# Reordered beginning, earlier scan terms and a reworked end of the expert stage in a two-layer diffusion trunk

## The edit

There are three parts. At the beginning, 12 identity products (`heat`) and the transposes of the parameters go ahead of the first modulation block, blocks 1 and 3 go between the first chunks of the projection rather than together ahead of its fourth, and their sums go into the middle of the third chunk. In the scan, the terms `off` of tile 1, direction 1, are formed and taken ahead of the outputs of step 3 instead of behind them. At the end of the expert stage, the first choice of tile 0 is weighted on ACT and added on DVE instead of by a diagonal product on PE; one of DVE's two last residual additions moves to POOL; the transposes for the next mixer get banks of their own; and two semaphores of the router become one.

```diff
--- before.py
+++ after.py
@@ -103,7 +103,8 @@
 ADA_BANK = 7
 STATE_AFTER = {-1: 0, 0: 1, 1: 2, 2: 3}
 FILL_BANK = (ADA_BANK, ADA_BANK - 1)
-OFF_AFTER = {1: (1, 0), 3: (1, 1), 5: (2, 0), 6: (2, 1)}
+OFF_AFTER = {1: (1, 0), 5: (2, 0), 6: (2, 1)}
+OFF_AHEAD = {3: (1, 1)}
 
 
 HY_FILTERS = [(s, x, t) for s in range(2) for x in range(2) for t in range(s + 1)]
@@ -135,11 +136,12 @@
         job(("xn", which, t, 1), "dve" + early, None, own[1])
 
     job(("cond",), "act")
+    job(("warm0",), "none", None, 6)
+    for i in range(5):
+        job(("par", i), "act")
     for g in range(2):
         job(("adaw", 0, g), "none", ("ada", 0, g), ADA_BANK)
         if g == 0:
-            for i in range(5):
-                job(("par", i), "act")
             for t in range(NT):
                 job(("xn", "mix0", t, 0), "first")
         job(("adaw", 0, g + 2), "act", ("ada", 0, g + 2), ADA_BANK)
@@ -174,6 +176,9 @@
             t, q = QUADS[step]
             if q == 3 and t + 1 < NT:
                 job(("cb", t + 1), "dve")
+            if step in OFF_AHEAD:
+                for g in range(2):
+                    job(("off", *OFF_AHEAD[step], g), "dve")
             job(("y", t, q), "dve")
         if step in STATE_AFTER:
             i = STATE_AFTER[step]
@@ -280,9 +285,9 @@
     moe(0)
     spread(0)
     for t in range(NT):
-        scaled("mix1", t)
+        scaled("mix1", t, own=((0, 1), (5, 6), (3, 4))[t])
     for c in range(4):
-        job(("lat", c) if c < 3 else ("kr",), "act", ("od", 3) if c == 3 else None)
+        job(("lat", c) if c < 3 else ("kr",), "act", ("od", 3) if c == 3 else None, (0, 1, 2, 7)[c])
     for c in range(8):
         job(("qk", c), "act", ("od", c // 4) if c % 4 == 3 else None)
         if c == 0:
@@ -981,6 +986,12 @@
                 took(pe, "xn", which, t, 1)
 
 
+            def heat(ps, n):
+
+                for i in range(n):
+                    last = mm(ps[:, 0:2 * P], ident, cst[:, 0:2 * P], True, True)
+                return last
+
             def first_ada_block(b, j):
                 ps = open_bank("adaw", 0, b)
                 arrived(("ada", 0, b))
@@ -1006,9 +1017,9 @@
                     last = tr(ps[:, cols(c)], xn["mix0"][:, t, cols(4 * h + c)])
                 last.then_inc(done, 1)
 
-            def first_x(c, h):
+            def first_x(c, h, part=range(4)):
                 w = block_view(("xbc", 0))
-                for k in range(4 * h, 4 * h + 4):
+                for k in (4 * h + i for i in part):
                     if c == 0:
                         first_taken(pe, h, k % 4)
                     last = mm(bank("xbc", c)[:, 0:T], w[:, k, c * P:(c + 1) * P], hT[:, k, :], k == 0, k == KD - 1)
@@ -1018,8 +1029,7 @@
             pe.wait_ge(S("cond_in"), 16 * 2)
             ps = open_bank("cond")
             tr(ps[:, 0:2 * KD], prow[0:2 * KD, 0, :]).then_inc(done, 1)
-            pe.wait_ge(S("silc"), 1)
-            first_ada_block(0, 0)
+            heat(open_bank("warm0"), 12).then_inc(done, 1)
             pe.wait_ge(S("rows_in"), 16 * (sum(len(t) for t in ROWS) - 2))
             for i in range(4):
                 ps = open_bank("par", i)
@@ -1027,6 +1037,8 @@
             ps = open_bank("par", 4)
             pe.wait_ge(S("d8"), 1)
             tr(ps[:, 0:KD], d8[0:KD, :]).then_inc(done, 1)
+            pe.wait_ge(S("silc"), 1)
+            first_ada_block(0, 0)
             for t in range(NT):
                 first_scaled(t, 0)
             first_ada_block(2, 1)
@@ -1036,12 +1048,16 @@
                 first_scaled(t, 1)
             pe.wait_ge(S("first_x_in"), 16)
             for c in range(4):
-                if c == 3:
-                    first_ada_block(1, 0)
-                    first_ada_block(3, 1)
                 took(pe, *PLAN[PRIOR[JOB[("xbc", c)]]][0])
-                first_x(c, 0)
-            first_ada_sums(1)
+                if c < 2:
+                    first_x(c, 0)
+                    first_ada_block(1 + 2 * c, c)
+                elif c == 2:
+                    first_x(c, 0, range(2))
+                    first_ada_sums(1)
+                    first_x(c, 0, range(2, 4))
+                else:
+                    first_x(c, 0)
             arrived(("xbc", 0))
             for c in range(4):
                 open_bank("xbc", c)
@@ -1182,6 +1198,8 @@
                     t, q = QUADS[step]
                     if q == 3 and t + 1 < NT:
                         chunk_scores(t + 1)
+                    if step in OFF_AHEAD:
+                        state_terms(*OFF_AHEAD[step])
                     outputs(step, t, q)
                 if step in STATE_AFTER:
                     chunk_state(STATE_AFTER[step])
@@ -1378,12 +1396,6 @@
                     last = mm(ps[:, 0:NG + E], hT[:, k, cols(t)], wr[:, k, :], k == 0, k == KD - 1)
                 last.then_inc(done, 1)
 
-            def heat(ps, n):
-
-                for i in range(n):
-                    last = mm(ps[:, 0:2 * P], ident, cst[:, 0:2 * P], True, True)
-                return last
-
             def by_token(l, t):
                 mixer_input("ffn%d" % l, t)
                 for h in range(2):
@@ -1537,12 +1549,13 @@
                 for t in range(NT):
                     for h in range(2):
                         ps = open_bank("last", l, t, h)
-                        pe.wait_ge(S("yg0%d" % h if t == 0 else "yg%d" % t), 16 * (l + 1))
-                        if t == 1:
-                            pe.wait_ge(s[("d_act", "d_dve")[h]], 2 * r)
-                        mm(ps[:, :], diag0[:, t, :], yg[t][:, 0, wide(h)], True, False)
+                        if t:
+                            pe.wait_ge(S("yg%d" % t), 16 * (l + 1))
+                            if t == 1:
+                                pe.wait_ge(s[("d_act", "d_dve")[h]], 2 * r)
+                            mm(ps[:, :], diag0[:, t, :], yg[t][:, 0, wide(h)], True, False)
                         pe.wait_ge(s[("d_act", "d_dve")[h]], 2 * r)
-                        mm(ps[:, :], pick_slot[:, t, :], ob[:, wide(h)], False, True).then_inc(done, 1)
+                        mm(ps[:, :], pick_slot[:, t, :], ob[:, wide(h)], t == 0, True).then_inc(done, 1)
                 if l == 1:
                     pe.wait_ge(S("rows_gff_in"), 48)
                     for h in range(2):
@@ -1986,10 +1999,9 @@
                     act.dma_start(rows_d[l][cols(t), :], htok[:, t, :]).then_inc(S("rows_out"), 16)
                 A_(scr[:, 510:511], eps[:, 0:1], ACT.Exp)
 
-                act.wait_ge(S("gl"), l + 1)
+                act.wait_ge(S("gl"), 2 * l + 2)
                 A_(rsc_g, rsc_g, ACT.Exp).then_inc(S("ge"), 1)
-                act.wait_ge(S("el"), l + 1)
-                A_(rsc_e, rsc_e, ACT.Exp).then_inc(S("ee"), 1)
+                A_(rsc_e, rsc_e, ACT.Exp).then_inc(S("ge"), 1)
                 A_(spare, eps[:, 0:1], ACT.Silu)
                 r = trips(act, l)
                 s = {x: S("%s%d" % (x, l)) for x in
@@ -2028,19 +2040,22 @@
                         take_down(n - 1, b, 16 * (i + b))
                         take_hidden(n, 1 - b)
                 n = 2 * r - 1
-                for t in range(NT):
+                for t in range(1, NT):
                     A_(diag0[:, t, :], ident, ACT.Copy, scale=ysw[:, t:t + 1])
                 full(act, "pick", l)
                 A_(pick_slot, bank("pick", l)[:, 0:T].rearrange("p (t n) -> p t n", t=NT), ACT.Copy).then_inc(taken["act"], 1)
                 take_down(n - 1, 0, 16 * (r - 1))
                 take_gate(n, 1)
                 take_hidden(n, 1)
+                for h in range(2):
+                    act.wait_ge(S("yg0%d" % h), 16 * (l + 1))
+                    A_(yg[0][:, 0, wide(h)], yg[0][:, 0, wide(h)], ACT.Copy, scale=ysw[:, 0:1]).then_inc(S("first_choice"), 1)
                 take_down(n, 1, 16 * r)
                 A_(spare, eps[:, 0:1], ACT.Sqrt)
 
                 def measure(t):
                     for h in range(2):
-                        act.wait_ge(S("xup2") if t == 2 else S("xup"), 2 * l + h + 1 if t == 2 else 4 * l + 2 * t + h + 1)
+                        act.wait_ge(S("xup2") if (t, h) == (2, 1) else S("xup"), l + 1 if (t, h) == (2, 1) else 5 * l + 2 * t + h + 1)
                         squares(t, h)
 
                 measure(0)
@@ -2569,7 +2586,7 @@
                 TT(rtok.rearrange("p c t e x -> p (c t) e x"), ohs.rearrange("p c t e -> p (c t) e").unsqueeze(3).to_broadcast([P, 2 * NT, E, 3]),
                    entry.unsqueeze(2).to_broadcast([P, 2 * NT, E, 3]), mult)
                 TT(rsc_g.rearrange("p (t g) -> p t g", t=NT), gl, over(gm_, NG), sub).then_inc(S("gl"), 1)
-                TT(rsc_e, m2_, m1, sub).then_inc(S("el"), 1)
+                TT(rsc_e, m2_, m1, sub).then_inc(S("gl"), 1)
 
                 full(dve, "pos", l)
                 pps = bank("pos", l)[:, 0:NT * E].rearrange("p (t e) -> p t e", t=NT)
@@ -2607,9 +2624,8 @@
 
                 table("tbl0", 0, PAIRS)
```

(30 more changed lines are left out.)

## The computation

```python
D_MODEL, SEQ, DEC_SEQ = 1024, 128, 256      # 384 tokens = 3 tiles of 128
mod = jnp.split(jax.nn.silu(c) @ w_ada[i] + b_ada[i], 6, axis=-1)     # six modulation vectors
h = rmsnorm(x, norm_mix[i]) * (1 + mod[1]) + mod[0]
# layer 0, scan: per chunk of 128 tokens and direction
y_diag = jnp.einsum('bclsh,bcshp->bclhp', cb * decay_in, xdt)
y_off = jnp.einsum('bclhn,bchpn->bclhp', Ch, entering) * jnp.exp(cs)[..., None]
y = y_diag + y_off
x = x + mod[2] * mixer(h)
# experts
weights = g_w * e_w / jnp.sum(e_w, axis=-1, keepdims=True)            # two per token
hid = jax.nn.silu(jnp.einsum('td,edf->tef', t, w_gate)) * jnp.einsum('td,edf->tef', t, w_up)
out = jnp.einsum('tef,efd->td', hid * combine[..., None], w_down)     # combine holds the weights
x = x + mod[5] * out
```

## Baseline

| | us |
|---|---|
| time, median of 3 runs (1292.32 to 1295.64) | 1292.66 |
| time of the profiled execution | 1294.83 |
| its span, first to last instruction | 1293.0 |
| PE busy | 1203.5 (93%) |
| DVE busy | 455.5 (35%) |
| ACT busy | 323.5 (25%) |
| POOL busy | 228.8 (18%) |
| chain that ended last: PE / DMA / DVE / POOL / issue / ACT | 75% / 14% / 4% / 3% / 2% / 2% |

### One profiled run, no edit

How to read it: one execution, slowest core, us unless ns; L and a number is a source line. 1 busy time by engine, 2 the same in 40 slices (tenths; PEclk the granted TensorE clock), 3 DMA queues, 4 the chain that set the end, 5 groups by cost and what they waited for, 6 DMA issues and landing times.

```text
span 1293.0 us, 16813 instructions
## 1 busy us (share of the span) xinstructions
PE 1203.5 (93%) x6474; PEld 676.4 (52%) x6474; DVE 455.5 (35%) x961; ACT 323.5 (25%) x829; POOL 228.8 (18%) x279
## 2 busy tenths in 40 slices
PE   4999998999999999989999878899999989999787
PEld 2455654555455555466555443755455576555443
DVE  1443078643237861152111112323374261111114
ACT  4213365301022300141111112414253331111112
POOL 1000053200033420111212111345010011212101
PEclk9999999999999999999999999899999999999999
DMA  9997830476850019439999998953330879999995
GB/s 342 336 387 274 315 108 1 165 278 244 327 178 1 22 44 387 177 120 394 419 418 418 420 421 355 371 83 50 138 110 1 325 262 419 419 419 420 421 420 207
DMA packets 94515, 343.14 MB, mean 265 GB/s; under 512 B 12734, under 2 KB 16532, under 8 KB 69617
## 3 DMA queue, kind: packets, MB, share of 16 engines
q1 hardware_dynamic: 73680, 309.47, 61.0%
q0 software_dynamic: 13872, 25.78, 7.3%
q10 hardware_dynamic: 6897, 6.97, 1.5%
HBM read 340.35 MB, written 28.43 MB: 285 GB/s over the span
## 4 chain that ended last, share of the span: by engine, by line
PE 75%; DMA 14%; DVE 4%; POOL 3%; issue 2%; ACT 2%; SPq 0%; DVEq 0%; ACTq 0%; POOLq 0%
PE bank L913 66%; PE bank L917 5%; DMA arena<-in_moe_w_down_dram 5%; DMA ring<-in_moe_w_down_dram 4%; DMA ring<-in_moe_w_up_dram 3%; PE bank L944 3%; DMA ring<-in_w_ada_dram 1%; PE bank L990 1%; PE bank L1664 1%; POOL ring L2848 1%; POOL hT L2851 1%; POOL arena L2851 1%; DMA arena<-in_hy_freq_dram 0%; DVE arena L2669 0%; POOL arena L2804 0%
## 5 line engine op out<-in xcount | busy, mean ns | idle before, releaser
L913 PE MATMUL bank<-ring,arena 128*64 128x256 f32 (+3 forms) x2592 | 422.5, 429 | 34.9 <-DMA ring<-in_moe_w_up_dram 12.2
L913 PEld LDWEIGHTS bank<-ring,arena 128*64 128x64 f32 (+1 forms) x2592 | 213.1, 143 | 215.6 <-issue 111.4
L913 PE MATMUL bank<-hT,ring 128*128 128x384 f32 (+2 forms) x928 | 295.6, 476 | 1.7 <-DVE hT L2256 1.7
L913 PEld LDWEIGHTS bank<-hT,ring 128*128 128x128 f32 x928 | 173.1, 193 | 120.6 <-issue 18.1
L913 PE MATMUL bank<-arena 128*64 128x256 f32 (+7 forms) x858 | 130.6, 396 | 6.7 <-DVE arena L2339 2.9
L2635 DVE TENSOR_TENSOR hT<-hT,bank 128x256 f32<-128x256 f32 x32 | 13.5, 421 | 242.4 <-ACT hT L2006 242.4
L913 PEld LDWEIGHTS bank<-arena 128*64 128x64 f32 (+3 forms) x858 | 62.2, 144 | 57.1 <-issue 35.0
L2006 ACT ACTIVATE hT<-bank 128x256 f32<-128x256 f32 x32 | 12.3, 384 | 231.2 <-PE bank L913 231.2
L917 PEld LDWEIGHTS bank<-cst,hT 128*128 128x128 f32 x368 | 46.7, 190 | 38.7 <-issue 34.5
L2640 DVE COPY arena<-bank 128x512 f32<-128x512 f32 x32 | 22.1, 691 | 121.2 <-PE bank L913 101.6
L913 PE MATMUL bank<-ring,hT 128*128 128x512 f32 x144 | 63.0, 594 | 0.0
(11 more groups left out here) (335 smaller groups left out, 1218.9 us busy)
## 6 DMA issues: line engine op xcount, KB each, us to landing
ring<-in_moe_w_up_dram SPq DMA_DIRECT2D x28, 2048.0 KB, 21.0
ring<-in_moe_w_down_dram SPq DMA_DIRECT2D x26, 2048.0 KB, 18.4
ring<-in_w_ada_dram SPq DMA_DIRECT2D x24, 2048.0 KB, 15.9
ring<-in_moe_w_gate_dram SPq DMA_DIRECT2D x24, 2048.0 KB, 21.1
ring<-in_ev_w_in_dram SPq DMA_DIRECT2D x10, 2048.0 KB, 11.5
arena<-in_moe_w_gate_dram SPq DMA_DIRECT2D x8, 2048.0 KB, 13.2
arena<-in_moe_w_down_dram SPq DMA_DIRECT2D x6, 2048.0 KB, 22.3
ring<-in_ev_w_out_dram SPq DMA_DIRECT2D x4, 2048.0 KB, 16.7
```

The costliest lines, as they stand in the source:

```text
L913: return nc.tensor.matmul(out, lhsT, rhs, start=start, stop=stop_, skip_group_check=True)
```

## Timing with the edit

About level: a run takes 0.33% more time than it did.

The changed kernel took 1296.33 us (median of 14 runs, 1292.99 to 1299.79) against 1292.49 us of the kernel before (14 runs, 1289.42 to 1295.64): a ratio of 1.0033, 95% interval 1.0023 to 1.0043. It is slower by some 4 us.

The account below looks back on a forecast made before the run. PE, or the expert-weight stream it releases, was taken to bound the kernel, so early savings reach the end. Beginning 4.0, scan 1.2, first expert stage's end 1.1 and program's end 0.5 sum to 6.8 us: 1286.0 us, range 1282.0 to 1290.2.

Parts of the forecast that it names:

- with their own banks they start earlier: First expert stage's end: transposes waiting 3.29 us for a bank start earlier, second tile still waiting for last sums; 1.1 us.
- The way to the other side: Weights no sooner, PE waits for blocks 1 and 3, ACT weighting delays last copy 1.2 us per stage: 1297 us; slower 0.07.
- The beginning: Start to projection: first modulation block 1.3 us, idle before modulated input's second half 1.5, 32 products 1.2; 4.0 us.
- The scan: Step 4's 2.93 us wait: terms come about 1 us sooner; 1.2 us counted, some from four products behind it.
- The end of the expert stage: Transposes' own banks and an addition moved to POOL: 1.1 us at first stage's end, 0.5 us at program's end.

## Looking back

### Why the prediction was wrong

I forecast 1286.0 us, 6.8 us faster. The kernel was slower, 1296.33 us against 1292.49 us (a ratio of 1.0033, interval 1.0023 to 1.0043), outside the range of 1282.0 to 1290.2 us.

**The main cause is one that the sum didn't have: the PSUM banks.** A product without a bank of its own takes the next of the eight in turn. The change fixes the banks of ten products that took theirs in turn, and so every later product of layer 1 that takes its bank in turn gets one two places off. In the output projection of layer 1's mixer, transposes then wait for DVE to empty the bank of the product that has just ended (1.51 us), and the next products for DVE to take the transposes (1.46 us); from layer 1's first query products to there each of three traces with the moved banks takes 176.1 us, and each of five with the old banks there 172.8 us. Moving the rotation on by two ahead of these transposes took the time from 1295.39 us to 1292.36 us. Doing so already at the first query product, which otherwise waits 0.70 us for a bank, brought 1289.54 us, a ratio of 0.9982 (0.9972 to 0.9993) to the kernel before, where the changed kernel, timed again, had 1.0028 (1.0017 to 1.0039), each against the kernel before on its own chip. The difference of the two ratios, 0.46%, is 5.9 us, known to some 2 us: the price of the moved banks. The other way round, the kernel before with only the new end of the expert stage had a ratio of 0.9993 with the old banks and of 1.005 with the new ones.

The step that failed is the one that said of the transposes behind the expert stage "with their own banks they start earlier" and counted 1.1 us for it. They do start earlier (808.11 us against 815.11 us); I looked at what these products got, and not at who gets the banks that they left, and put that at nothing without a reason. It cost the 5.9 us. The plan and its rotation were in the source, and the order of the banks in layer 1 could have been written down from it.

The Trainium skill, in "Perfetto Trace Analysis", section "Optimizing Tensor Performance", says that independent groups of products should rotate through different banks so that emptying one overlaps the products of the next. The traces agree: where the rotation brought a product to the bank just filled, the overlap was lost, 1.51 us and 0.70 us of idle PE.

**4.0 us of the 5.9 us are seen in the traces** (3.32 us in the output projection, all that its two gaps cost, and 0.70 us at the first query product). The rest is within the intervals of the two ratios, and some of it is clock: in one of three traces the 32 products behind the two waits ran at a granted clock of 0.89 and took 15.70 us instead of 14.00 us. How much of the rest is clock stays open.

**The way to the other side ended near the measured time by luck.** I had put the loss, should one come, at 1297 us, from late weights, from waits for modulation blocks and from a copy on ACT. The first two were seen, but the kernel with the beginning and the scan alone was faster with them in it, and the third cost nothing that can be seen; the loss came from the banks, which that sentence doesn't name.

**The beginning was right in kind and too large.** I counted 4.0 us. The first modulation block did fall from 3.64 us to 1.92 us, and the 1.51 us of idle time ahead of the projection's second half went. But the products of the projection's next weight block started only 2.5 us earlier (59.25 us, mean of the five traces with the new beginning, against 61.80 us, mean of three with the old), since PE there waits 0.35 to 0.97 us for weights in each of the five and, in four of them, 0.59 to 1.18 us for a modulation block, together 1.0 to 1.7 us. Time saved on PE ran into the loads; I had named this as a way to the other side and given it too little weight.

Two readings behind that count were weaker than they looked. I took the 3.64 us for half the clock, but the profile gives a granted clock of 1.00 over that block, so the runs show that it halved and not why. And the 12.25 us of the 32 products behind the idle time came from one trace, at a granted clock of 0.86; in two others of the same code, behind the same wait, they took 12.19 us and 10.56 us, so the 1.2 us counted there are won in some executions and not in all. By windows (the stretch, its length, busy time and instructions of PE, PEld, DVE, ACT and POOL, then the granted clock of PE, DMA share and GB/s), the kernel before:

```profile
18.00:21.70 3.70, 3.62 (x17) 0.73 (x17) 1.18 (x4) 3.48 (x12) 0.00 (x0) 1.00 1.05 387
46.14:58.30 12.16, 12.16 (x32) 6.71 (x32) 7.01 (x13) 6.01 (x17) 1.26 (x2) 0.86 0.90 305
```

And the trace with 10.56 us, that of the new end of the expert stage with its banks alone:

```profile
48.13 10.56 PE L913 MATMUL bank<-hT,ring 128*128 128x384 f32 x32 [1.51 <-DVE hT L2259]
```

**The scan was right in size.** I counted 1.2 us. The wait for the terms fell from 2.93 us to 1.72 us, which is the 1.2 us by itself. The four products behind it, from which I had expected a part, took 1.98 us in all five traces with the new order, against 3.51, 1.98 and 3.68 us in three with the old, so the 3.51 us were not there in each execution either. From the projection's next weight block to the expert stage it is 1.4 us (514.97 us against 516.39 us, means). No run had the scan's part alone.

The beginning and the scan alone measured 1290.10 us, a ratio of 0.9979 (0.9969 to 0.9989), that is 2.6 us faster, where I had 5.2 us. Up to the first expert stage the traces show 4.0 us (574.22 us against 578.19 us, means), the upper end of that interval; whether a part is lost behind that was not shown.

**The end of the expert stage brought nothing that the runs show.** I counted 1.6 us. With the old banks it measured 1291.21 us, a ratio of 0.9993 (0.9981 to 1.0005), which holds 1.6 us and holds nothing too; added to the beginning and the scan, with its own banks and the rotation put right, it left the ratio where it was, 0.9982 against 0.9979. The early transposes are done 3.5 us before those of the second tile start. The idle time has moved and not gone: the second tile's transposes wait 3.47 us for ACT and start 19.41 us behind the last down products, where all of them started 18.85 us behind in the kernel before. From the last down products to layer 1's query products the traces with the early transposes take 40.5 to 42.1 us and the two with the old end 39.9 and 41.8 us. The weighting on ACT, which I feared for 1.2 us in each stage, does hold up the first sums (2.25 us of waiting in the kernel with only the new end and the old banks), but that kernel is not slower for it.

### What to carry to other kernels

Where buffers are handed out in turn, giving a product a fixed buffer moves every later one; print the assignment before and after a change, and look for products that get the buffer of the one just ahead of them. When one part of a change wins and another loses, the sum hides both: an edit of two lines that puts the rotation right was worth more here (5.9 us) than the beginning and the scan together (2.6 us). And where single executions differ by more than the change is worth, compare traces by stretches between landmarks, and leave the verdict to medians.

### What the runs showed of the hardware

The granted clock of PE differs between executions of the same code, at places where PE had waited or had done narrow products, and each of the places shown here is worth some 1.7 us. Behind thirty narrow products (16 columns each) ahead of the scan, the same 16 products took 7.10 us in three of five traces of the new beginning, and 5.41 us in the other two. They took 5.41 us in all three traces of the old beginning too; whether the new one brings the slower case was not shown. In the output projection of layer 1, the 32 products behind two waits of 1.5 us took 14.00 us twice, and 15.70 us, at a granted clock of 0.89, once. By windows (the stretch, its length, busy time and instructions of PE, PEld, DVE, ACT and POOL, then the granted clock of PE, DMA share and GB/s), the changed kernel, the narrow products first, then the 16, and then the 32 products of the output projection:

```profile
155.00:158.60 3.60, 3.60 (x32) 3.42 (x30) 0.52 (x4) 2.31 (x5) 0.00 (x0) 1.00 1.16 410
158.60:165.60 7.00, 7.00 (x19) 3.93 (x19) 0.26 (x2) 1.59 (x3) 0.00 (x0) 0.76 1.00 337
...
1011.20:1025.20 14.00, 13.95 (x34) 6.25 (x35) 2.04 (x4) 1.74 (x4) 0.00 (x0) 1.00 0.78 322
```

And the changed kernel with the rotation put right at the transposes before layer 1's experts, the narrow products and the 16:

```profile
155.60:158.80 3.20, 3.20 (x31) 3.19 (x29) 0.52 (x4) 2.31 (x5) 0.00 (x0) 1.00 0.97 338
158.80:164.10 5.30, 5.30 (x18) 3.20 (x19) 0.26 (x2) 1.59 (x3) 0.00 (x0) 1.00 0.91 306
```

The narrow products ran at the full granted clock (1.00, the upper of the two levels, 2.4 GHz) in both; the products behind them at 0.76 in one, that is for part of the time at the lower level of 1.2 GHz, and at 1.00 in the other. PE waited for nothing in either. The spread of 6 to 7 us between the 14 runs of a kernel is of the size that a few such places make; that they are its whole cause was not shown.
